# The last 2 MB of down weights in three column parts, and a final norm in two column halves, in a streamed mixture-of-experts block

## The chip, the cores and the metric

One core of a Trainium2 chip runs the whole program. The metric is the device time of one execution in microseconds (us). TensorE (PE) multiplies; its weight loads stand as PEld. VectorE (DVE) and ScalarE (ACT) do the elementwise work, GpSimd (POOL) little, and SyncE (SP) issues nearly all DMAs. Matrix products land in PSUM, which has eight banks of 512 fp32 columns; everything else lives in SBUF.

## What is computed

One encoder layer on 256 tokens of width 1024: attention and a pooling mixer, a residual, then a feed-forward layer of 32 experts of which each token takes four, a residual, and a final RMS norm. The change touches only the end of it:

```python
def expert_ffn(xb, e, w_gate_up, b_gate_up, w_down, b_down):
    gu = xb @ w_gate_up[e] + b_gate_up[e]
    gate = jnp.minimum(gu[:, :D_FF], SWIGLU_LIMIT)
    up = jnp.clip(gu[:, D_FF:], -SWIGLU_LIMIT, SWIGLU_LIMIT)
    h = (up + 1.0) * gate * jax.nn.sigmoid(SWIGLU_ALPHA * gate)
    return h @ w_down[e] + b_down[e]
...
    out = jax.ops.segment_sum(y_rows, stok, num_segments=n_tok)
...
def rms_norm(x, g):
    xf = x.astype(jnp.float32)
    y = xf * lax.rsqrt(jnp.mean(xf * xf, axis=-1, keepdims=True) + NORM_EPS)
    return (y * g.astype(jnp.float32)).astype(x.dtype)
...
        x = x + moe_ffn(h2, w_router[layer], b_router[layer], w_gate_up[layer],
                        b_gate_up[layer], w_down[layer], b_down[layer])
    return rms_norm(x, final_norm_g)
```

All of it is fp32. The weights of the 32 experts are 403 MB and are read once.

## The kernel before

**Streaming.** An expert's weights are twelve chunks of 1 MB: eight of gate and up weights (chunk k holds 128 rows of the model width, 2 x 1024 columns) and four of down weights (chunk c holds two steps f = 2c and 2c+1 of 128 hidden rows each, 1024 output columns). SP loads them, mostly two chunks per DMA, into 16 slots of `ring` and a few other places. SP's program order is the order of the loads, and a load waits until `chunks_used` says that its slot is free. The last expert's four down chunks are loaded by four DMAs of 1 MB each (line 521).

**One expert.** Each expert has up to 64 token slots. `down_step` takes one down chunk: for each of its two steps f, two matmuls multiply the hidden rows (stationary, 128 rows by 64 columns) with the first and the second 512 output columns (`down_w`, half 0 and 1). The two halves go to partitions 0 to 63 and 64 to 127 of one PSUM bank, so that they use different columns of the array and run side by side. Each fp32 matmul is two MATMUL instructions in the trace. Afterwards ACT and DVE copy the two halves to `wide`, and `combine` multiplies a scatter matrix with them and adds to `acc`, four banks: token tile 0 or 1 (`tt`) by column half.

**The end.** `last_pair` on PE does the last two experts, 30 and 31. Its last lines are: four down chunks of expert 30; then four of expert 31 into bank `BM`, with `combine_one(0, (0,))` (expert 30's rows for token tile 0) ahead of the third; then `combine_one(0, (1,))`, and `combine_one(1)` (expert 31, both tiles), which waits for the two copies of `BM` (lines 812 and 1225). Then the final norm: ACT squares all 1024 columns of a tile with a running sum (line 819) and takes the root (822); DVE has one multiplication ahead of that (1334), takes the inverse (1329) and multiplies sum, inverse and gain in one instruction out of PSUM (1337 for tile 0, 1340 for half of tile 1); ACT does the other half of tile 1 (825). Three DMAs write the result (524, 526, 828). Nothing is scheduled by a planner: each engine's order is the order of the code, and semaphores join them.

## Time and profile before

| what | us |
|---|---|
| median of 3 runs | 1028.36 (1028.3 to 1029.08) |
| the profiled execution, first to last instruction (span) | 1026.2 |
| PE busy | 978.7 (95%) |
| DVE busy | 215.3 (21%) |
| ACT busy | 104.8 (10%) |
| HBM read | 417.10 MB, 407 GB/s over the span |

The span is 2.2 us shorter than the median of the runs; what lies around the first and the last instruction makes up the rest. A busy PE is not a PE at its peak: the ends of matmuls are modelled, and successive ones overlap by some 0.16 us. The granted clock of PE is full (1.00, the level of 2.4 GHz) in every stretch quoted below up to the last matmul.

### The profile page before, as it was taken

The page shows a single profiled execution, that of the slowest core. Times are in us where ns is not written, and L with a number is a line of the kernel's source. Part 1 is how long each engine was busy: PE and PEld are TensorE (multiplying, and loading weights), DVE is VectorE, ACT ScalarE, POOL GpSimd, SP SyncE. Part 2 cuts the span into 40 slices and gives each one's busy share as a digit, 9 for nine tenths or more (in the row PEclk, how much of TensorE's full clock was granted, in tenths as well). Part 3 has the DMA queues.
Part 4 walks back from the last instruction along what each step waited for, and adds up shares of the span by engine and source line. Part 5 has one row for each costly group of instructions (what it writes and reads, how often), then busy time and mean ns, then how long its engine had stood idle before and what let it go on. Part 6 is the DMA issues. An engine that isn't in the chain of part 4 may idle for free.

```text
span 1026.2 us, 11169 instructions
## 1 busy us (share of the span) xinstructions
PE 978.7 (95%) x4610; PEld 418.4 (41%) x4610; DVE 215.3 (21%) x472; ACT 104.8 (10%) x181; POOL 8.5 (1%) x27
## 2 busy tenths in 40 slices
PE   9999999999999999899999999999999989898996
PEld 7685534343434333333434343433334333332432
DVE  2234423121121211121212112121112121120121
ACT  2251200000000000000000000000000000000102
POOL 0010000000000000000000000000000000000000
PEclk9999999999999999999999999999999999999999
DMA  9967799999999999999999999999999999999995
GB/s 337 420 274 291 266 383 427 429 428 429 428 429 429 429 429 427 428 427 426 429 429 429 429 429 429 427 429 429 428 428 429 428 427 429 429 429 427 427 426 215
DMA packets 35392, 418.51 MB, mean 408 GB/s; under 512 B 4364, under 2 KB 5032, under 8 KB 10152
## 3 DMA queue, kind: packets, MB, share of 16 engines
q1 hardware_dynamic: 33584, 417.09, 96.7%
q10 hardware_dynamic: 1784, 1.08, 0.4%
q8 instruction: 18, 0.29, 0.1%
q14 instruction: 6, 0.05, 0.0%
HBM read 417.10 MB, written 1.05 MB: 407 GB/s over the span
## 4 chain that ended last, share of the span: by engine, by line
PE 69%; DMA 25%; DVE 3%; issue 2%; ACT 1%; SPq 0%; DVEq 0%; ACTq 0%
PE bank L1349 56%; DMA ring<-in_w_gate_up_dram 13%; PE acc L1349 12%; DMA ring<-in_w_down_dram 12%; DVE area L1160 1%; DVE area L1157 1%; PE bank L1751 1%; DVE area L1096 1%; DMA ring<-in_w_in_dram 1%; ACT wpool L745 1%; DVE sel L858 0%; DVE area L1164 0%; ACT late L819 0%; PE bank L1582 0%; DVE masks L1073 0%
## 5 line engine op out<-in xcount | busy, mean ns | idle before, releaser
L1349 PE MATMUL bank<-ring,area 128*64 128x512 f32 (+1 forms) x1832 | 411.5, 594 | 13.4 <-DMA ring<-in_w_gate_up_dram 13.4
L1349 PEld LDWEIGHTS bank<-ring,area 128*64 128x64 f32 (+1 forms) x1832 | 132.1, 138 | 283.9 <-issue 254.1
L1349 PE MATMUL bank<-ring,wpool 128*64 128x512 f32 x864 | 192.3, 596 | 11.4 <-DMA ring<-in_w_down_dram 6.6
L1154 DVE TENSOR_SCALAR area<-bank 128x512 f32<-128x512 f32 x31 | 21.4, 692 | 444.2 <-PE bank L1349 444.2
L1349 PEld LDWEIGHTS bank<-ring,wpool 128*64 128x64 f32 x864 | 59.8, 137 | 123.9 <-issue 107.9
L741 ACT ACTIVATE bank<-area 128x512 f32<-128x512 f32 x32 | 19.2, 602 | 495.2 <-DVE area L1154 495.2
L1349 PE MATMUL bank<-masks,xres 128*128 128x128 f32 x492 | 66.0, 287 | 2.1 <-DVE masks L1073 0.3
L1349 PEld LDWEIGHTS bank<-masks,xres 128*128 128x128 f32 x492 | 60.4, 196 | 17.7 <-issue 16.6
L1178 DVE COPY wide<-bank 64x512 f32<-64x512 f32 x30 | 20.8, 694 | 198.9 <-PE bank L1349 192.6
L1349 PE MATMUL acc<-wide,masks 128*128 128x512 f32 x120 | 55.5, 606 | 0.0
L1349 PE MATMUL bank<-area 128*64 128x512 f32 (+2 forms) x228 | 47.0, 559 | 0.6 <-DVE area L931 0.5
L750 ACT ACTIVATE wide<-bank 64x512 f32<-64x512 f32 x30 | 17.7, 589 | 243.0 <-PE bank L1349 243.0
L1349 PE MATMUL bank<-bias,sel 64*128 64x512 f32 x124 | 36.9, 641 | 0.0
L1349 PEld LDWEIGHTS acc<-wide,masks 128*128 128x128 f32 x120 | 21.6, 190 | 33.7 <-issue 33.7
L1751 PE MATMUL bank<-ident,area 128*128 128x128 f32 x128 | 22.2, 296 | 10.8 <-DVE area L1164 10.8
L1349 PE MATMUL acc<-area,ring 128*128 128x256 f32 x128 | 28.3, 381 | 0.5 <-DMA ring<-in_w_in_dram 0.5
L1349 PEld LDWEIGHTS bank<-area 128*64 128x64 f32 x228 | 15.5, 137 | 31.6 <-issue 29.4
L1751 PEld LDWEIGHTS bank<-ident,area 128*128 128x128 f32 x128 | 19.0, 206 | 22.9 <-DVE area L1164 17.6
L1096 DVE TENSOR_TENSOR area<-bank,vecT 128x512 f32<-128x512 f32 x30 | 20.7, 688 | 34.3 <-PE bank L1349 34.3
L745 ACT ACTIVATE wpool<-bank 128x512 f32<-128x512 f32 x30 | 17.9, 597 | 79.1 <-PE bank L1751 79.0
L1349 PEld LDWEIGHTS acc<-area,ring 128*128 128x128 f32 x128 | 24.1, 190 | 3.9 <-DVE area L873 0.7
L1349 PE MATMUL acc<-ring,area 128*64 128x512 f32 (+2 forms) x80 | 24.0, 576 | 0.1
(195 smaller groups left out, 429.1 us busy)
## 6 DMA issues: line engine op xcount, KB each, us to landing
ring<-in_w_gate_up_dram SPq DMA_DIRECT2D x113, 2048.0 KB, 24.5
ring<-in_w_down_dram SPq DMA_DIRECT2D x54, 2048.0 KB, 25.6
area<-in_w_gate_up_dram SPq DMA_DIRECT2D x13, 2048.0 KB, 18.9
late<-in_w_down_dram SPq DMA_DIRECT2D x5, 2048.0 KB, 17.2
ring<-in_w_down_dram SPq DMA_DIRECT2D x6, 1024.0 KB, 41.9
ring<-in_w_in_dram SPq DMA_DIRECT2D x8, 512.0 KB, 9.9
ring<-in_w_in_dram SPq DMA_DIRECT2D x4, 1024.0 KB, 17.1
ring<-in_w_out_dram SPq DMA_DIRECT2D x4, 1024.0 KB, 15.7
```

The costliest lines, as they stand in the source:

```text
L741: a.activation(BG[:], gatec, ACT.Sigmoid, scale=ALPHA).then_inc(sig_ok, 1)
L745: a.activation(dst, BG[:].rearrange("p (j t) -> p j t", j=4), ACT.Copy).then_inc(hT_c, 1)
L750: a.activation(ypair[lo:lo + SLOTS, 0:HALF], BY[0:SLOTS, :], ACT.Copy).then_inc(y_lo, 1)
L1096: v.tensor_tensor(xT[:, 4 * kh:4 * kh + 4, :], src[:].rearrange("p (k t) -> p k t", k=4), G2[:, 4 * kh:4 * kh + 4].unsqueeze(2).to_broadca ...
L1154: v.tensor_scalar(gatec, gbank[:], LIMIT, None, ALU.min).then_inc(gc, 1)
L1157: v.tensor_scalar(upc, ubank[:], LIMIT, -LIMIT, ALU.min, ALU.max).then_inc(uc, 1)
L1160: v.scalar_tensor_tensor(out=upc, in0=upc, scalar=1.0, in1=gatec, op0=ALU.add, op1=ALU.mult).then_inc(tm, 1)
L1178: v.tensor_copy(ypair[lo:lo + SLOTS, HALF:D], BY[SLOTS:P, :]).then_inc(y_hi, 1)
L1349: return t.matmul(o, l, r, start=start, stop=stop, skip_group_check=True)
L1751: m = t.transpose(BG[:, j * P:(j + 1) * P], upc[:, j::4], ident[:])
```

## The change

Five things change.

1. **Woven columns.** Half 0 and half 1 of the output columns are no longer columns 0 to 511 and 512 to 1023: blocks of 128 columns alternate between the halves (`woven`). Then any run of 256 neighbouring output columns holds 128 of each half. All down products of all experts read their weights so (`down_w`), and the residual and `b_down` are laid out to match. `banked` is the matching view of `acc`.
2. **Three column parts.** The last two chunks of expert 31 (2 MB) come as three DMAs: all 512 rows of output columns 0 to 511, then 512 to 767, then 768 to 1023 (`LAST_PARTS`: 2, 1 and 1 blocks per half). Each part has a PSUM bank of its own (`part_bank`: `BM`, `BU`, `BG`), and `last_part` finishes a part as soon as its columns are there. The first two chunks are multiplied part by part too (`whole_step`).
3. **Copies by part.** The three parts are copied to `wide` one by one, all 128 partitions at once: ACT the first and third, DVE the second.
4. **Combine in pieces.** Expert 31 is added for the first two blocks of each half, then, after the third part, for the last two blocks one by one.
5. **The norm in halves.** The squares are summed over the first and the second two blocks of each half (`early_squares`, `late_squares`); the gain is multiplied in by DVE out of PSUM in four instructions (`gained`), and the inverse afterwards in SBUF (`finished`). PE waits for `fsq` and `fmul` before it writes the last blocks, since the early squares and products read the same four banks.

```diff
+    LAST_PARTS = [(0, 2), (2, 1), (3, 1)]
...
+        def woven(v, lo=0, n=4):
+
+            return v.rearrange("p (q g c) -> p g q c", g=2, c=P)[:, :, lo:lo + n, :]
...
         def down_w(slot, s, half):
-            lo = s * D + half * HALF
-            return place(slot)[:, lo:lo + HALF]
+            return woven(place(slot)[:, s * D:(s + 1) * D])[:, half]
...
+                elif m > LAST_SINGLE:
+                    sp.wait_ge(chunks_used, base + m + 2 - RING)
+                    for n, (lo, w) in enumerate(LAST_PARTS):
+                        src = rows_of(NE - 1, c, 2)[:, :, 2 * P * lo:2 * P * (lo + w)]
...
+            def early_squares():
+
+                for tt in range(TT):
+                    act.wait_ge(sum_ok, tt + 1)
+                    if tt == 1:
+                        act.wait_ge(fmul, 1)
+                    a.activation(squares[tt], banked(acc[:, tt, :], 0, 2), ACT.Square,
+                                 accum_out=stat[:, 8 + tt:9 + tt]).then_inc(fsq, 1)
+                act.wait_ge(fsq, 2)
+                a.activation(stat[:, 12:14], stat[:, 8:10], ACT.Copy, scale=1.0 / D, bias=EPS).then_inc(fsq, 1)
...
+            def gained(tt, lo=0):
+
+                dve.wait_ge(gain_c, 2)
+                dve.wait_ge(sum_ok, tt + lo + 1)
+                if lo or tt == 0:
+                    dve.wait_ge(fsq, (4, 2)[tt] if lo else 1)
+                v.tensor_tensor(woven(xn[:, tt, :], lo, 2), banked(acc[:, tt, :], lo, 2), woven(fgrow, lo, 2),
+                                ALU.mult).then_inc(fmul, 1)
...
+            def part_step(n, f, slot):
+
+                lo, w = LAST_PARTS[n]
+                for hf in range(2):
+                    m = mm(part_bank(n, slice(hf * SLOTS, (hf + 1) * SLOTS)),
+                           hid31[:, f % 4, f // 4 * SLOTS:(f // 4 + 1) * SLOTS],
+                           down_w(slot, f % 2, hf)[:, lo:lo + w, :], start=(f == 0), stop=(f == KF - 1))
+                return m
```

**PE at the end of the program**, from the last expert's first down chunk on (`late` holds its hidden rows and the scatter matrices, `wide` the copied outputs, `acc` the sums). Before:

```order
568 L1349 MATMUL bank<-ring,late 64x512 [waits chunk_in2,hT_c,info_c]
569 L1349 MATMUL bank<-ring,late 64x512 x3
570 L1349 MATMUL bank<-ring,late 64x512 [waits last_in0]
571 L1349 MATMUL bank<-ring,late 64x512 x3
572 L1349 MATMUL acc<-wide,late 128x512 [waits y30,scat_ok]
573 L1349 MATMUL acc<-wide,late 128x512
574 L1349 MATMUL bank<-ring,late 64x512 [waits chunk_in4]
575 L1349 MATMUL bank<-ring,late 64x512 x3
576 L1349 MATMUL bank<-ring,late 64x512 [waits last_in1]
577 L1349 MATMUL bank<-ring,late 64x512 x3
578 L1349 MATMUL acc<-wide,late 128x512 [waits y30,scat_ok]
580 L1349 MATMUL acc<-wide,late 128x512 [waits y31,scat_ok]
```

Now, from the last two chunks on:

```order
580 L1407 MATMUL acc<-wide,late 128x512 x2
581 L1407 MATMUL bank<-ring,late 64x256 [waits chunk_in4]
582 L1407 MATMUL bank<-ring,late 64x256 x7
583 L1407 MATMUL bank<-ring,late 64x128 [waits last_in1]
584 L1407 MATMUL bank<-ring,late 64x128 x7
585 L1407 MATMUL acc<-wide,late 128x256 [waits y31]
586 L1407 MATMUL acc<-wide,late 128x256 x3
587 L1407 MATMUL bank<-ring,late 64x128 [waits last_in2]
588 L1407 MATMUL bank<-ring,late 64x128 x7
589 L1407 MATMUL acc<-wide,late 128x128 [waits fmul,fsq,y31]
590 L1407 MATMUL acc<-wide,late 128x128 x3
591 L1407 MATMUL acc<-wide,late 128x128 [waits y31]
```

The products and the sums now alternate four times instead of twice, expert 30's sum for tile 1 has moved ahead of the last two chunks, and the sums for the last blocks wait for `fsq` and `fmul`.

**ACT at the same place** (`stat` holds sums and roots). Before:

```order
137 L810 ACTIVATE wide<-bank 64x512 [waits chunks_used]
138 L812 ACTIVATE wide<-bank 64x512 [waits chunks_used]
139 L790 UNCONDITIONAL_BRANCH
140 L819 ACTIVATE late,stat<-acc 128x1024 [waits sum_ok]
141 L822 ACTIVATE stat<-stat 128x1 [waits fsq]
142 L819 ACTIVATE late,stat<-acc 128x1024 [waits fmul,sum_ok]
```

Now:

```order
145 L862 ACTIVATE wide<-bank 128x256 [waits part_ok]
146 L791 ACTIVATE area,stat<-acc 128x512 [waits sum_ok]
147 L791 ACTIVATE area,stat<-acc 128x512 [waits fmul,sum_ok]
148 L794 ACTIVATE stat<-stat 128x2 [waits fsq]
149 L865 ACTIVATE wide<-bank 128x128 [waits part_ok]
150 L801 ACTIVATE area,stat<-acc 128x512 [waits fmul,sum_ok]
151 L804 ACTIVATE stat<-stat 128x1 [waits fsq]
152 L801 ACTIVATE area,stat<-acc 128x512 [waits fmul,sum_ok]
```

The copy of the third part stands in ACT's queue behind both early squares, and the second of those waits for DVE's first product.

## Rows read from the trace of the kernel before

**Rows 1.** The page: chain that ended last, shares of the span by engine.
```profile
PE 69%; DMA 25%; DVE 3%; issue 2%; ACT 1%; SPq 0%; DVEq 0%; ACTq 0%
```

**Rows 2.** The page: instruction groups, busy us, mean ns | idle before, what ended it.
```profile
L1349 PE MATMUL bank<-ring,area 128*64 128x512 f32 (+1 forms) x1832 | 411.5, 594 | 13.4 <-DMA ring<-in_w_gate_up_dram 13.4
...
L1349 PE MATMUL bank<-ring,wpool 128*64 128x512 f32 x864 | 192.3, 596 | 11.4 <-DMA ring<-in_w_down_dram 6.6
```

**Rows 3.** The chain's last pieces in order of time: start us, us, what.
```profile
962.18 41.94 DMA ring<-in_w_down_dram
...
1004.17 7.09 PE bank L1349 x32
```

**Rows 4.** Timeline of the end: start us, us, engine, line, operation [idle before <- releaser].
```profile
1007.65 3.60 PE L1349 MATMUL bank<-ring,late 128*64 128x512 f32 x16
...
1011.18 1.13 PE L1349 MATMUL acc<-wide,late 64*128 64x512 f32 x4
...
1012.24 3.74 PE L1349 MATMUL bank<-ring,late 128*64 128x512 f32 x16
...
1014.04 0.20 PEld L1349 LDWEIGHTS bank<-ring,late 128*64 128x64 f32 x4 [0.75 <-DMA ring<-in_w_down_dram]
...
1015.91 2.95 PE L1349 MATMUL acc<-wide,late 64*128 64x512 f32 x12
...
1016.03 0.69 DVE L1225 COPY wide<-bank 64x512 f32<-64x512 f32 x1 [7.47 <-PE bank L1349]
1016.84 0.33 PEld L1349 LDWEIGHTS acc<-wide,late 64*128 64x128 f32 x4 [0.63 <-issue]
...
1018.97 0.69 DVE L1334 TENSOR_TENSOR xres<-acc,late 128x512 f32<-128x512 f32 x1 [2.24 <-PE acc L1349]
...
1021.07 0.35 SPq L524 DMA_DIRECT2D out_dram<-late  x1
...
1021.42 0.75 DVE L1340 SCALAR_TENSOR_TENSOR late<-acc,stat,late 128x512 f32<-128x512 f32 x1
...
1022.21 0.76 SPq L526 DMA_DIRECT2D out_dram<-late  x1
```

**Rows 5.** Timeline of PE in the front, same columns: narrower matmuls.
```profile
55.39 7.07 PE L1349 MATMUL bank<-area,ring 128*128 128x256 f32 x32
62.40 1.52 PE L1349 MATMUL bank<-area 128*64 128x256 f32 x16
63.84 0.49 PE L1349 MATMUL acc<-area 64*128 64x256 f32 x2
```

**Rows 6.** Timeline of PE later: 16 matmuls of 128 columns.
```profile
953.08 2.05 PE L1349 MATMUL bank<-masks,xres 128*128 128x128 f32 x16
```

**Rows 7.** Stretches: bounds, us, busy by engine, granted clock, DMA share, GB/s.
```profile
10.00:12.00 2.00, 2.00 (x11) 1.77 (x10) 0.90 (x4) 1.32 (x3) 0.00 (x0) 1.00 1.02 412
16.00:24.00 8.00, 8.00 (x38) 6.81 (x38) 0.17 (x1) 0.00 (x0) 0.00 (x0) 1.00 1.07 365
```

**Rows 8.** DMA issues: engine, count, KB each, us from issue to landing.
```profile
out_dram<-late SPq DMA_DIRECT2D x1, 256.0 KB, 3.6
```

**Rows 9.** DVE and ACT groups by shape: busy us, mean ns | idle before.
```profile
L1065 DVE TENSOR_SCALAR masks<-masks,stat 128x128 f32<-128x128 f32 x28 | 6.8, 284 | 0.5
...
L1190 DVE TENSOR_SCALAR late<-iota,rank 128x64 f32<-128x64 f32 x8 | 1.4, 248 | 0.0
...
L1337 DVE SCALAR_TENSOR_TENSOR late<-acc,stat,late 128x1024 f32<-128x1024 f32 x1 | 1.3, 1283 | 0.0
...
L1329 DVE RECIPROCAL stat<-stat 128x1 f32<-128x1 f32 x2 | 0.3, 158 | 0.2 <-ACT stat L822 0.2
```

**Rows 10.** ACT groups by shape, same columns.
```profile
L597 ACT ACTIVATE area<-bank,vecT 128x128 f32<-128x128 f32 x8 | 2.2, 382 | 2.5 <-DVE vecT L867 2.5
...
L819 ACT ACTIVATE late<-acc 128x1024 f32<-128x1024 f32 x2 | 2.0, 1023 | 1.7 <-PE acc L1349 1.4 <-DVE xres L1334 0.3
...
L707 ACT ACTIVATE stat<-stat 128x1 f32<-128x1 f32 x1 | 0.2, 203 | 0.0
```

More of the change, by code:

```diff
@@ L201, in ylast, with part_bank, y31_part, banked @@
         def ylast(r, half):
-            c = HALF * (r ^ half)
-            return wide[half * SLOTS:(half + 1) * SLOTS, c:c + HALF]
+            return wide[half * SLOTS:(half + 1) * SLOTS, r * HALF:(r + 1) * HALF]
+        def woven(v, lo=0, n=4):
+            return v.rearrange("p (q g c) -> p g q c", g=2, c=P)[:, :, lo:lo + n, :]
+        def part_bank(n, rows=slice(0, P)):
+            lo, w = LAST_PARTS[n]
+            return (BM, BU, BG)[n][rows, lo * P:(lo + w) * P]
+        def y31_part(n):
+            lo, w = LAST_PARTS[n]
+            return wide[:, HALF + lo * P:HALF + (lo + w) * P]
+        def banked(v, lo=0, n=4):
+            return v.rearrange("p (g q c) -> p g q c", g=2, c=P)[:, :, lo:lo + n, :]
+        squares = [banked(part(1024 + HALF * tt, HALF), 0, 2) for tt in range(TT)]
         hidT_all = wide[:].rearrange("p (a b) -> p a b", a=KF)
@@ L757, in fast_expert, with late_squares @@
                 rows_out((e + 1) * PER_EXPERT, r)
+            def early_squares():
[7 more added lines that the diff above has]
+                a.activation(stat[:, 12:14], stat[:, 8:10], ACT.Copy, scale=1.0 / D, bias=EPS).then_inc(fsq, 1)
+            def late_squares():
+                for tt in range(TT):
+                    act.wait_ge(sum_ok, tt + 3)
+                    act.wait_ge(fmul, tt + 2)
+                    a.activation(squares[tt], banked(acc[:, tt, :], 2, 2), ACT.Square,
+                                 accum_out=stat[:, 4 + tt:5 + tt]).then_inc(fsq, 1)
+                    act.wait_ge(fsq, tt + 4)
+                    a.activation(stat[:, 10 + tt:11 + tt], stat[:, 4 + tt:5 + tt], ACT.Sqrt, scale=1.0 / D,
+                                 bias=stat[:, 12 + tt:13 + tt]).then_inc(frt, 1)
             with act.If(crowded):
@@ L789, in _ @@
                 a.activation(stat[:, 15:16], epsc[:], ACT.Sqrt).then_inc(warm, 1)
+                early_squares()
+                late_squares()
             with act.Else():
@@ L1290, in _ @@
                     for hf in range(2):
-                        rows = xres[:, tt, hf * HALF:(hf + 1) * HALF]
-                        v.tensor_tensor(rows, rows, bank[2 * tt + hf], ALU.add).then_inc(n_acc, 1)
+                        rows = woven(xres[:, tt, :])[:, hf]
+                        v.tensor_tensor(rows, rows, bank[2 * tt + hf].rearrange("p (q c) -> p q c", c=P),
+                                        ALU.add).then_inc(n_acc, 1)
                 with dve.Fori(0, NE) as e:
@@ L1306, in _ @@
                         for hf in range(2):
+                            rows = woven(xres[:, tt, :])[:, hf]
                             v.scalar_tensor_tensor(
-                                out=xres[:, tt, hf * HALF:(hf + 1) * HALF], in0=bank[5 + hf][:],
-                                scalar=gate[:, tt, bass.ds(e, 1)],
-                                in1=xres[:, tt, hf * HALF:(hf + 1) * HALF], op0=ALU.mult,
+                                out=rows, in0=bank[5 + hf].rearrange("p (q c) -> p q c", c=P),
+                                scalar=gate[:, tt, bass.ds(e, 1)], in1=rows, op0=ALU.mult,
                                 op1=ALU.add).then_inc(n_acc, 1)
@@ L1325, in _, with finished @@
                 last_pair()
-            def final_inverse(tt):
+            def finished(tt):
                 dve.wait_ge(frt, tt + 1)
@@ L1330, in final_inverse @@
                 dve.wait_ge(finv, tt + 1)
[L1332 to L1341 removed]
+                lo = HALF * tt
+                v.tensor_scalar(xn[:, tt, lo:D], xn[:, tt, lo:D], stat[:, 10 + tt:11 + tt], None,
+                                ALU.mult).then_inc(fin, 1)
+            gained(1, 2)
+            gained(0, 2)
+            dve.wait_ge(fmul, 4)
+            finished(0)
+            finished(1)
         @block.tensor
@@ L1881, in last_pair @@
                 pe.wait_ge(hT_c, e + 2)
-                for c in range(DOWN_CHUNKS):
-                    if c == 2:
-                        combine_one(0, (0,))
-                    down_step(c, last_slot(1, UP_CHUNKS + c), hid31, BM)
-                combine_one(0, (1,))
-                combine_one(1)
+                whole_step(0, last_slot(1, UP_CHUNKS))
+                pe.wait_ge(scat_ok, NE // 2)
+                pe.wait_ge(y30, 2)
+                combine_one(0, (0,))
+                whole_step(1, last_slot(1, UP_CHUNKS + 1))
+                combine_one(0, (1,))
+                slot = chunk_wait(NLOOP - 1, ring_at[1, UP_CHUNKS + 2], "ring")
+                last_part(0, slot)
+                pe.wait_ge(last_in[1], 16)
+                last_part(1, slot)
+                pe.wait_ge(y31, 1)
+                combine_one(1, range(TT), 0, 2, sum_ok)
+                pe.wait_ge(last_in[2], 16)
+                last_part(2, slot)
+                pe.wait_ge(y31, 2)
+                pe.wait_ge(fsq, 2)
+                pe.wait_ge(fmul, 2)
+                combine_one(1, range(TT), 2, 1)
+                pe.wait_ge(y31, 3)
+                combine_one(1, range(TT), 3, 1, sum_ok)
             def fast_expert(i, r, q, stage, last=False):
```

92 lines of the change are left out of this document (49 added, 43 removed).

## Prediction

> **What bounds the kernel now.** I read four views, from the whole to the end. First the chain that ended last: 69% of the span goes through PE and 25% through DMA [rows 1], so weight streaming and products are close to balance. Then the instruction groups: PE's waits that a weight DMA ended sum to 13.4 us in front of gate and up chunks and 6.6 us in front of down chunks [rows 2], about 2% of the span. Before the last two experts the loads set the pace, and what happens to PE there by a few per cent is covered. Third, the chain's last pieces: after 41.94 us of DMA the last piece that a load delays starts at 1004.17, and from there PE runs for 7.09 us on its own [rows 3]. Fourth, the timeline of the end [rows 4]: 16 matmuls, a visit to the sums (4), 16 matmuls, a visit (12), with no gap that is longer than a change of operands. The last chunk's weights came at 1014.04, the moment when PE had finished the chunk before it. So load and PE end together, and **from 1004 on the path is PE's work, then the norm, then the store**. The change splits the waiting for the last 2 MB; but that waiting is not there in the profile. What it costs in PE's changeovers and in new waits counts.
>
> **Prices of PE.** Two matmuls side by side take one slot. A 512-column slot takes 0.43 us: 16 matmuls, 8 slots, in 3.60 less the last one's overlap of 0.16 [rows 4]. A 256-column slot takes (7.07 - 0.16) / 32 = 0.216 [rows 5]. For 128 columns there are two rows: the group at 62.40 has four slots of 256 and four of 128 columns and the next shape starts 1.44 later [rows 5], which leaves (1.44 - 0.86 - 0.14 for the changeover) / 4 = 0.11; the later group gives (2.05 - 0.16) / 16 = 0.118 [rows 6]. I take 0.11, since that shape (128 rows by 64 stationary columns) is the one that the parts use, and keep 0.118 for the range. So narrow slots cost in proportion to their columns: a step f in three parts is 0.43 + 4 x 0.11 = 0.87, where it was 0.86. A visit to the sums has a fixed price: eight slots from 1007.65 end at 1011.09, the visit starts at 1011.18 and ends at 1012.24, 1.15 us for two slots of 0.43. That is 0.3 on top of the slots [rows 4].
>
> **The woven columns** change no count. Every down product now streams four runs of 128 columns instead of 512 in a row. I take nothing for it: the runs are still 512 bytes. If it cost something, 20 us of DMA waits [rows 2] cover it up to the last two experts; behind them it would show. The residual and `b_down` in woven order are one-off work at the front beside loads: nothing.
>
> **The loads.** Part 0 consists of runs of 2 KB, parts 1 and 2 of 1 KB. The stretch with 2 KB runs moved 365 GB/s, the one with 4 KB runs in DMAs of 512 KB 412 [rows 7]. Counting back from 1014.04 at 412 GB/s, the chunk before the last two landed at about 1009. Part 0 (1.05 MB at 365) then lands near 1012. For 1 KB runs no row stands here; between 412 and half of 365 GB/s parts 1 and 2 take 1.3 to 2.9 us each, and land by 1013.3 to 1014.9 and 1014.6 to 1017.8. PE comes to them at 1013.5, 1015.2 and 1017.2 (below). So the loads stay hidden but for 0.6 us at the worst end, and that lies inside a longer wait that follows. The three DMAs are issued some 40 us ahead, so their issue costs nothing; behind them on SP stand only the stores.
>
> What the loads look like by the notes: the Trainium skill, DMA: Bandwidth & Descriptors, section Bandwidth, asks for DMAs of at least 1 MiB and gives 341 GB/s for 1 MB, which speaks against parts of 512 KB. Taken at its word, each part would lose its start-up time again. The stretch with queued DMAs of 512 KB, 412 GB/s, does not agree.
>
> **PE's new order**, from 1007.65. Whole step, 2 x 0.87, to 1009.4. Sum of tile 0, 0.86 + 0.3, to 1010.55. Second whole step to 1012.3. Sum of tile 1 to 1013.45. Part 0, eight slots of 0.216, to 1015.2. Part 1, eight of 0.11, to 1016.05; ACT has copied part 0 by then. Sum of the first two blocks, 4 x 0.216 + 0.3, to 1017.2. Part 2 to 1018.1. Without waits the last sums, 8 x 0.11 + 0.3, would end at 1019.3. Before, the last slot ended 0.16 before 1015.91 + 2.95, at 1018.7 [rows 4]. So two more visits (0.6) are the whole of it.
>
> **The new wait.** PE may not write the last blocks before both early squares and both products are read out. The sum of tile 1 is seen 0.27 us after its slot ends (1018.86 - 0.16 to 1018.97 [rows 4]): 1017.5. DVE's product is 0.69, as the one at 1018.97, to 1018.2; ACT's second square waits for it, and takes half of 1.02 plus some 0.19 for reading the sum, 0.70, to 1018.95 [rows 10]. PE starts 0.12 after a release (copy end 1016.72, PE 1016.84 [rows 4]): 1019.05. That is **0.95 us of waiting** on PE, and nothing but the last sums is queued behind it. On ACT the copy of part 2 stands behind that square and a 0.2 us instruction; with 0.3 to 0.38 for it (0.382 is a 128-column row with a scale [rows 10]) it ends at 1019.55, seen at 1019.65, just as PE needs it for the last block. Last sums: 0.2 + 4 x 0.11, then 4 x 0.11, to 1020.15, seen at 1020.4. Before it was 1018.97: **1.45 us later**.
>
> The reason for that wait is told by the Trainium skill too (PSUM — Partial Sum Buffer, section PSUM bank collisions raise a hardware error): two engines may not touch one bank's partitions at once, whatever the columns. It speaks against halving by columns within a bank. Were it not so, the sum would be 0.95 less; no run shows it here.
>
> **The norm after it.** DVE now has: two products of 512 columns (0.69 each), inverse 0.16, 1024 columns scaled in SBUF, inverse, 512 columns scaled. In-place scaling out of SBUF costs 284 ns for 128 columns and 248 for 64 [rows 9], 0.56 ns per column; 1024 take 0.79 and 512 take 0.50. With 0.25 for hand-overs the sum is 0.69 x 2 + 0.32 + 0.79 + 0.50 + 0.2 = 3.2. Before, from 1018.97 to the end of line 1340 at 1022.17, it was also 3.2 [rows 4]. The squares run beside it. So **halving the norm gives nothing back on DVE**: the squares got shorter, the products are new.
>
> **The store.** The last DMA of the result is issued at 1020.4 + 3.2, 1023.6, against 1022.21, and lands 3.6 later [rows 8]. The first comes later by 1.8, at 1022.9 instead of 1021.07 [rows 4], since it now waits for two products more; so the 1 MB leaves in a shorter time, and the end moves by 1.4 to 1.8. I take 1.5. The sum: + 0.6 (visits) + 0.95 (wait) - 0.1 (rounding of the slots) + 0.05 (store) = 1.5. Against the span of 1026.2 that is 1027.7, and against the median, 2.2 above the span, **1029.9**. This is 0.15% more, less than the 0.2% that a measurement of this kernel can tell from no change (1026.3 to 1030.4 counts as the same).
>
> **Rivals.**
> *Scaling at the old rate (slower).* If DVE's scaling of 1024 and 512 columns takes 1.28 and 0.75 as lines 1337 and 1340 did [rows 4, 9], the tail grows by 0.49 + 0.25: 1030.6. For it: those two are the only rows of this length with a scalar per partition; against it the two short rows out of SBUF. It decides from about 0.55 us on.
> *Woven columns slow PE (slower).* If runs of 128 columns cost a tenth more per down product, the twelve steps after 1004 (10.4 us) grow by 1.0: 1030.9. Earlier, a tenth of 31 experts' down work (6.9 us each) is 21 us, the size of the cover. No row has such runs; narrow matmuls at their full rate [rows 5] speak against it.
> *Parts late.* A lone store of 256 KB took 3.6 us from issue to landing [rows 8]; if each small part cost even 2.9 us in turn, part 2 came at 1017.8, which the wait covers; at 3.6 each it is 1019.2, which puts its end to 1020.1 and adds 1.1: 1031.0. The 412 GB/s [rows 7] speak against it.
> *The loads lag more than here (gain).* If the last MB often lands later than in this profile by x, the kernel before pays x, the new one only what exceeds 2 us. It would need x = 3.5 us to be faster by 0.2%; the runs before spread by 0.8. With x = 2: 1027.9, against a kernel before of 1028.4.
>
> That the change doesn't do what it says is excluded by the order of the instructions.
>
> **How the numbers follow.** Forecast 0.68 (1029.2 to 1030.6: 0.118 per slot adds 0.3, a wait or a hand-over 0.4 either way), of which 0.08 lies above 1030.4; scaling 0.10, woven 0.05, parts 0.04, all slower; lag 0.13, of which 0.04 is faster. So faster 0.04, same 0.69, slower 0.27. The range takes in most of the lag and of the two slower cases: 1028.7 to 1030.9.
>
> **What would show it.** In the profile after: part products at 0.11 us per slot; a gap on PE of about 1 us before the last 128-column sums, ended by ACT's square; the last sum near 1020.2; scaling of 1024 columns near 0.8 us; parts landed before PE asks. I am wrong if PE waits for a part, if the gap is missing, or if pieces before 1004 moved.

## The result, and the profile after

The changed kernel takes **1030.42 us** (median of 13 runs, 1029.9 to 1031.15), the kernel before 1028.02 in the same comparison (13 runs, 1027.13 to 1029.08). The ratio is 1.0023, with a 95% interval from 1.0016 to 1.003: 2.4 us slower, at the edge of the 0.2% that was called measurable, which the interval takes in. The prediction had 1029.9 with a range of 1028.7 to 1030.9. So the time lies in the range, in its upper half; whether it is still "within 0.2%", the likeliest case, these runs do not decide. The profiled execution took 1029.97 with a span of 1028.2, 2.0 more than the span before; those 2.0 us are what the views can explain.

The page of the kernel after: the chain that ended last by engine, and the two groups that answer to [rows 2].

```profile
PE 71%; DMA 22%; DVE 3%; issue 2%; ACT 1%; SPq 0%; DVEq 0%; ACTq 0%
...
L1407 PE MATMUL bank<-ring,area 128*64 128x512 f32 (+1 forms) x1832 | 411.1, 594 | 12.9 <-DMA ring<-in_w_gate_up_dram 12.9
...
L1407 PE MATMUL bank<-ring,wpool 128*64 128x512 f32 x864 | 194.5, 601 | 9.5 <-ACT wpool L771 4.8
```

Nothing moved in the long middle: the waits for gate and up chunks are 12.9 us where they were 13.4, and the streaming products have the same 594 ns. The down products' 601 ns against 596 is no sign of the woven columns: over the whole record the six kernels with plain columns give 596 to 600 ns, the six with woven ones 595 to 601. The chain's last pieces (start us, us, what) answer to [rows 3]:

```profile
963.69 40.28 DMA ring<-in_w_down_dram
...
1004.02 5.39 PE bank L1407 x40
```

The last piece of work that a load delays starts at 1004.02, where it was 1004.17. So in these executions the two kernels enter the last 22 us together, and the whole difference is made there. The timeline of that stretch (start us, us, engine, line, operation, idle before and who ended it):

```profile
1007.50 1.91 PE L1407 MATMUL bank<-ring,late 128*64 128x256 f32 x24
...
1013.34 2.82 PE L1407 MATMUL bank<-ring,late 128*64 128x256 f32 x32
...
1016.09 1.14 PE L1407 MATMUL acc<-wide,late 64*128 64x256 f32 x8
...
1017.16 1.09 PE L1407 MATMUL bank<-ring,late 128*64 128x128 f32 x16
...
1018.13 0.60 ACT L791 ACTIVATE area<-acc 128x512 f32<-128x512 f32 x1 [0.60 <-DVE late L1265]
...
1018.92 1.16 PE L1407 MATMUL acc<-wide,late 64*128 64x128 f32 x16 [0.67 <-ACT area L791]
1018.96 0.26 ACT L865 ACTIVATE wide<-bank 128x128 f32<-128x128 f32 x1
...
1020.17 1.29 DVE L1265 TENSOR_TENSOR late<-acc,late 128x512 f32<-128x512 f32 x2 [1.54 <-PE acc L1407]
...
1021.70 0.75 DVE L1392 TENSOR_SCALAR late<-late,stat 128x1024 f32<-128x1024 f32 x1
...
1022.48 0.36 SPq L550 DMA_DIRECT2D out_dram<-late  x1
1022.56 0.72 ACT L870 ACTIVATE late<-late,stat 128x512 f32<-128x512 f32 x1 [0.58 <-DVE stat L1389]
1022.56 0.48 DVE L1392 TENSOR_SCALAR late<-late,stat 128x512 f32<-128x512 f32 x1
1023.07 0.34 SPq L552 DMA_DIRECT2D out_dram<-late  x1
1023.31 0.38 ACTq L872 DMA_DIRECT2D out_dram<-late  x1
```

PE walks through the parts with no wait for a load. The one wait is the predicted one: part 2 is finished at 1018.1, and the last sums start at 1018.92 when ACT's second early square (1018.13, itself released by DVE's product) is over. From there the sums are seen at 1020.17 instead of 1018.97 [rows 4], and the last store is issued at 1023.31 instead of 1022.21, 1.1 us later. The span is 2.0 us longer. **So, counted from the last issue, 0.9 us were lost after the last instruction that computes anything**, in the store. Its three DMAs (engine, KB, us from issue to landing):

```profile
out_dram<-late SPq DMA_DIRECT2D x1, 512.0 KB, 3.5
out_dram<-late SPq DMA_DIRECT2D x1, 256.0 KB, 3.3
out_dram<-late ACTq DMA_DIRECT2D x1, 256.0 KB, 4.5
```

The last one took 4.5 us, where the last one before took 3.6 [rows 8]. The stretches of the end tell why. After (bounds, us, busy by engine, granted clock, DMA share of 16 engines, GB/s):

```profile
1024.30:1025.30 1.00, 0.00 (x0) 0.00 (x0) 0.00 (x0) 0.00 (x0) 0.00 (x0) 0.50 0.96 369
1025.30:1026.30 1.00, 0.00 (x0) 0.00 (x0) 0.00 (x0) 0.00 (x0) 0.00 (x0) 0.50 0.79 289
1026.30:1027.40 1.10, 0.00 (x0) 0.00 (x0) 0.00 (x0) 0.00 (x0) 0.00 (x0) 0.50 0.06 24
```

The same stretches of the kernel before:

```profile
1022.90:1023.90 1.00, 0.00 (x0) 0.00 (x0) 0.00 (x0) 0.00 (x0) 0.00 (x0) 0.50 0.97 375
1023.90:1024.70 0.80, 0.00 (x0) 0.00 (x0) 0.00 (x0) 0.00 (x0) 0.00 (x0) 0.50 0.86 330
1024.70:1025.40 0.70, 0.00 (x0) 0.00 (x0) 0.00 (x0) 0.00 (x0) 0.00 (x0) 0.50 0.06 23
```

The store flows at some 370 to 390 GB/s and then has a thin end in which the share is 0.06, that is one engine of sixteen. It is 1.1 us long after and 0.7 before. One engine has been held up by about that much, and in both kernels there is a candidate. The DMA queues of the kernel after between 1023.2 and 1024.5 (queue, kind: packets, MB, share of 16 engines) have this one beside the store's:

```profile
q8 instruction: 1, 0.02, 5.6%
```

The kernel before has it between 1021.2 and 1022.4:

```profile
q8 instruction: 1, 0.02, 5.5%
```

This one packet of 0.02 MB occupies one engine for about 1.1 us (5.6% of sixteen engines over 1.3 us is 1.16). After, it runs from 1023.30 to 1024.46, wholly on the store, which begins to flow at about 1023.3; before, from 1021.31 to 1022.36, half of it ahead of the store's flow, which began at about 1021.9. The theory to test: **this is PE's code, fetched when PE jumps over the code of its other branch at the end of the program; PE now reaches that jump later in relation to the store, and so the fetch lies on the store.** The rival: the store is slow because its three pieces now leave within 0.83 us of each other (1022.48 to 1023.31) and not within 1.14.

### The profile page after: what moved, and what is told of

It reads as the page before. It is cut to its first block, busy times and chain, and to the rows that moved or that the text cites. A ratio compares the mean times of both kernels' runs of the same rounds, so it can differ in the third digit from the quotient of the medians.

```text
span 1028.2 us, 11346 instructions
## 1 busy us (share of the span) xinstructions
PE 981.6 (95%) x4690; PEld 424.3 (41%) x4690; DVE 216.0 (21%) x475; ACT 105.5 (10%) x187; POOL 8.5 (1%) x27
## 4 chain that ended last, share of the span: by engine, by line
PE 71%; DMA 22%; DVE 3%; issue 2%; ACT 1%; SPq 0%; DVEq 0%; ACTq 0%
PE bank L1407 58%; DMA ring<-in_w_gate_up_dram 13%; PE acc L1407 12%; DMA ring<-in_w_down_dram 9%; DVE area L1204 1%; DVE area L1201 1%; DVE area L1140 1%; PE bank L1812 1%; ACT wpool L771 1%; DMA xres<-in_x_dram 0%; DVE sel L902 0%; PE bank L1438 0%; DVE late L1265 0%; PE bank L1640 0%; DVE area L917 0%
## 5 line engine op out<-in xcount | busy, mean ns | idle before, releaser
L1407 PE MATMUL bank<-ring,area 128*64 128x512 f32 (+1 forms) x1832 | 411.1, 594 | 12.9 <-DMA ring<-in_w_gate_up_dram 12.9
L1407 PE MATMUL bank<-ring,wpool 128*64 128x512 f32 x864 | 194.5, 601 | 9.5 <-ACT wpool L771 4.8
```

What stands on the lines that cost most here:

```text
L1407: return t.matmul(o, l, r, start=start, stop=stop, skip_group_check=True)
```

## The experiments

All runs are compared with runs of the kernel before on the same chip. A useful measure besides the time is the **tail**: from the start of PE's last visit to the sums to the end of the span. It is 10.3 us before (1015.91 to 1026.2) and 9.3 after (1018.92 to 1028.2).

**Woven columns alone.** The views of weights, residual, `b_down` and norm are woven. In the norm this splits tile 0's multiplication into two instructions, and tile 1's two stores wait for both of its halves; the rest is as before:

```diff
         def down_w(slot, s, half):
-            lo = s * D + half * HALF
-            return place(slot)[:, lo:lo + HALF]
+            return woven(place(slot)[:, s * D:(s + 1) * D])[:, half]
```

> The kernel before with the woven columns alone: all down products read four runs of 128 columns, loads, copies, sums and their order as before. The norm keeps its order; its multiplication of tile 0 is split by bank (two of 512 columns instead of one of 1024, 0.75 each), and tile 1's two stores wait for both of its halves. Theory (weaving is free, the cost sits in the visits, the wait and the store): down slots stay at 0.43 us, the last sum stays near 1018.9, time 0 to 0.3 us above the kernel before. Rival (woven reads slow PE): down slots of 0.45 us or more, DMA waits in front of down chunks shrink over the whole program, last sum at 1019.7 or later, time 0.8 us or more above.

Measured: 1028.21 us against 1028.21, ratio 1.0001 (0.9992 to 1.001), span 1026.2 as before. The groups of PE from 1004 on (busy us, mean ns) show the woven products:

```profile
L1363 PE MATMUL bank<-ring,late 128*64 128x512 f32 x32 | 7.3, 598 | 0.0
```

It is 598 ns a record, and 599 for the plain ones in the same stretch before. From the piece at 1004 to the last visit PE takes 11.74 us in both (1004.32 to 1016.06; before 1004.17 to 1015.91). Weaving costs PE nothing, and the rival that it slows PE is out. That the whole times are equal is in part luck: the first store is issued 2.24 us after the last sum and not 2.10, and the store is held up less at its end (table below).

**Three parts, without the early norm.** The loads and products by part as in the change, the copies by part, but one visit to the sums at the end, and the norm as before:

```diff
+                last_part(0, slot)
+                pe.wait_ge(last_in[1], 16)
+                last_part(1, slot)
+                pe.wait_ge(last_in[2], 16)
+                last_part(2, slot)
+                pe.wait_ge(y31, 1)
+                combine_one(1, range(TT), 0, 2)
+                pe.wait_ge(y31, 3)
+                combine_one(1, range(TT), 2, 2, sum_ok)
```

> The changed kernel without the early sums and without the norm in halves: woven columns, three loads, three parts, three copies, then expert 31's sums in one visit (eight slots of 256 columns) and the norm of the kernel before (as in e1). Theory: PE never waits for a part, one visit more than before (0.3 us), part 2 leaves its copy to hide behind the first four slots; last sum near 1019.2, time 0.3 to 0.7 us above the kernel before. Rival (the loads in parts are the cost): PE waits for part 1 or 2, or the last landing is past 1016, and the time is 1.5 us or more above. Rival (the author's gain is in the parts): the time is below the kernel before by 0.5 us or more.

Measured: 1028.81, ratio 1.0006 (0.9997 to 1.0014), span 1026.5. The timeline of its end:

```profile
1013.51 3.69 PE L1390 MATMUL bank<-ring,late 128*64 128x256 f32 x48
...
1017.13 2.00 PE L1390 MATMUL acc<-wide,late 64*128 64x256 f32 x16
```

PE runs through all three parts in one row without a wait for a load, and the last sum is seen at 1019.25, 0.28 later than before. The parts are nearly free, and their loads are hidden, as predicted. The time is 0.6 above the kernel before, inside the 0.3 to 0.7 expected, though its interval takes in no change.

**Four visits, the old norm, no wait.** The changed kernel without the squares and products of the first half, so that PE's last sums need not wait for them; the whole squares and the gain come after the last sums, as before:

```diff
-                combine_one(1, range(TT), 0, 2, sum_ok)
+                combine_one(1, range(TT), 0, 2)
...
-                pe.wait_ge(fsq, 2)
-                pe.wait_ge(fmul, 2)
```

> The changed kernel with its order of parts and sums (four visits), but with the norm of the kernel before, so that nothing reads the sums early and PE's wait for the early squares and products is gone. Theory: last sum near 1019.4 (0.7 earlier than in the changed kernel), then the norm of before; time 0.6 to 1.1 us above the kernel before, so about 1.3 to 1.8 below the changed one. Rival (the visits are the cost, not the wait and what follows): 2 us or more above the kernel before.

Measured: 1030.17, ratio 1.002 (1.001 to 1.0029), span 1027.6. That is a miss: 2.0 above the kernel before is far more than the 0.6 to 1.1 expected, about where the rival stood (the visits are the cost: 2 or more), and hardly less than the changed kernel's 2.4. Its timeline:

```profile
1018.14 1.16 PE L1391 MATMUL acc<-wide,late 64*128 64x128 f32 x16
...
1019.12 1.02 ACT L791 ACTIVATE late<-acc 128x1024 f32<-128x1024 f32 x1 [0.59 <-PE acc L1391]
1019.42 0.69 DVE L1370 TENSOR_TENSOR xres<-acc,late 128x512 f32<-128x512 f32 x1 [2.89 <-PE acc L1391]
...
1020.80 1.41 DVE L1375 SCALAR_TENSOR_TENSOR late<-acc,stat,late 128x512 f32<-128x512 f32 x2
...
1023.11 1.11 SPq L552 DMA_DIRECT2D out_dram<-late  x1
```

The wait is gone and the last sums start 0.78 earlier (1018.14 against 1018.92): so much is the wait worth. But the last store is issued at 1023.15 against 1023.31. In between the old norm took 3.64 us (1019.42 to 1023.06) where it took 3.2 before. The reason is in the second row: the sums of tile 0 and of tile 1 now come almost together (1019.1 and 1019.4; before at 1018.04 and 1018.97), so that the squares of tile 0 no longer run ahead of the last sum; 0.13 of the 0.44 is tile 0's multiplication in two instructions (1.41 against 1.28). So it is not the visits alone: the last sum is 0.45 later than before, the old norm behind it 0.44 longer. **With sums that come in pieces the halved norm is worth 0.8 us to DVE's end** (3.64 against 2.87). Up to the issue of the first store it is worth 0.5 (2.31 us after the last sum in the changed kernel, 1020.17 to 1022.48; 2.81 here, 1019.42 to 1022.23), and the table below shows that this is what counts: it does not quite pay for the wait of 0.78 that it causes.

**All three stores together.** The kernel before, with the first store held back until the tile behind it is done as well:

```diff
-            sp.wait_ge(fin, 1)
+            sp.wait_ge(fin, 2)
```

> The kernel before with the store of token tile 0 held back until the last multiplication is done, so that all three stores start together; nothing else differs. Theory A (packing the stores together is what made the changed kernel's end move 0.9 us more than its last multiplication did): the end moves by 0.9 us or more. Theory B (it is the 16 KB instruction transfer, which in the changed kernel lies on the first store and in the kernel before is half over when that store starts): here the transfer is over before the first store's packets, the stores drain without a straggling engine, and the time is 0.2 to 0.6 us above the kernel before.

Measured: 1028.48, ratio 1.0004 (0.9995 to 1.0013), span 1026.4. The three stores are issued within 0.43 us, the first 0.9 later than before (1021.92 against 1021.07). The fetch was over at 1022.25 here, before the store flowed, and there is no stretch at 0.06:

```profile
1024.80:1025.60 0.80, 0.00 (x0) 0.00 (x0) 0.00 (x0) 0.00 (x0) 0.00 (x0) 0.50 0.88 323
1025.60:1026.40 0.80, 0.00 (x0) 0.00 (x0) 0.00 (x0) 0.00 (x0) 0.00 (x0) 0.50 0.00 0
```

The time alone (0.2 to 0.3 lost) does not decide against the rival, because this run differs in two things: it packs the stores and it has no fetch on them. The flow does: 1 MB went out in 2.82 us (1022.80 to 1025.62) with the tightest packing of all runs, where the kernel before took 3.46 (1021.92 to 1025.38). Tight packing makes the store no slower; what this run pays is that the first piece leaves later.

**PE kept from its jump.** The kernel before, with matmuls behind the last sums into two banks that nobody reads any more; five rounds in the first run, ten in the second:

```diff
                 combine_one(1)
+                for _ in range(5):
+                    for hf in range(2):
+                        mm((BG, BU)[hf][:], scat_one[1][hf * SLOTS:(hf + 1) * SLOTS, 0:P], ylast(1, hf))
```

> The kernel before, with ten more matmuls of 512 columns (five slots of 0.43 us, 2.15 us in all) on PE after its last sums, into two banks that nobody reads any more. Neither the last sums nor the norm nor the issue of the stores waits for them. Theory (the code lies on the store): PE reaches its jump 2.15 us later, the second transfer of code moves to about 1023.5 to 1024.5, whole onto the store, and the end moves by 0.5 to 1.0 us although the stores are issued when they were (1021.07, 1022.18, 1022.21). Rival (only the issue of the stores counts): 0.0 plus or minus 0.2.

> The same with twenty matmuls, 4.3 us. Theory (the code lies on the store): the second transfer comes at about 1025.6, behind the bulk of the store (over by 1024.7 in the kernel before); now the first one, at about 1022.3 to 1023.3, lies on it: the last store lands 0.3 to 0.9 us later than before, and the end of the program, which has to wait for PE's own end, may move by up to 1.5. Rival (only the issue of the stores counts, and PE's end is not in the path): 0.0 plus or minus 0.2; rival (PE's end is the path): 0.3 + 2.15 above the run with ten.

Measured: 1029.34 for the first, ratio 1.0014 (1.0005 to 1.0024), span 1027.1; 1030.38 for the second, ratio 1.0021 (1.0011 to 1.003), span 1031.4 in a profiled execution that was 3 us above its median. First the run with five rounds. PE's extra work in its timeline:

```profile
1018.57 4.49 PE L1349 MATMUL bank<-wide,late 64*128 64x512 f32 x20
```

Its last store among the DMA issues:

```profile
out_dram<-late SPq DMA_DIRECT2D x1, 256.0 KB, 4.5
```

And the stretch in which its flow ends:

```profile
1024.80:1026.20 1.40, 0.00 (x0) 0.00 (x0) 0.00 (x0) 0.00 (x0) 0.00 (x0) 1.00 0.06 20
```

The ten matmuls are twenty records and took 4.3 us and not 2.15: the trace lists each matmul of the code as two records, and the expectation (and the prediction, where it speaks of two matmuls side by side) took the records for instructions. The prices per slot of 512 columns are not touched by that. The fetch came at 1023.44 to 1024.53, where it was expected: 2.1 us later for 4.3 us of work. So the fetch does not follow the end of PE's work by a fixed time (2.4 us behind it before, 0.4 here); that the jump is taken while matmuls are still queued would explain it, but is only argued. The stores were issued at 1020.98, 1022.09 and 1022.11, a tenth earlier than before, and still the end came 0.9 later: the last store took 4.5 us, as in the changed kernel, and one engine of sixteen is left over for 1.4 us. Now ten rounds, PE's extra work in the timeline:

```profile
1022.36 8.78 PE L1349 MATMUL bank<-wide,late 64*128 64x512 f32 x40
```

And the last store:

```profile
out_dram<-late SPq DMA_DIRECT2D x1, 256.0 KB, 3.3
```

PE works through the whole store here, and no fetch lies on it: one is over at 1022.72, the flow runs from 1025.62 to 1028.66, and the next fetch comes from 1028.67, with PE still at work. The store takes 3.3 again; the fetch that was expected to lie on it does not. So it is not a busy PE that slows the store but the fetch. The end of this run is PE's own (1022.36 + 8.78 = 1031.1, span 1031.4): for so much work the last rival, that PE's end is the path, is right, though the median is 1.0 above the run with five rounds and not 2.15.

**PE's jump moved to the start.** The two branches change places, in the changed kernel and in the one before, so that PE runs off the end and jumps at the beginning instead:

```diff
-            with pe.If(roomy):
-                first_pair()
...
-            with pe.Else():
+            with pe.If(crowded):
...
+            with pe.Else():
+                first_pair()
```

> The changed kernel; PE's two branches only change places, so that PE runs off the end of the branch that it takes and no longer jumps over the other one at the end. Theory (a transfer of PE's code lies on the store): in the changed kernel two transfers of some 16 KB on the queue that the profile names instruction follow PE's jump at the end, and the second (1023.30 to 1024.46) holds one of the 16 DMA engines while the store runs; the last store landed 4.5 us after its issue. Without the jump neither is there, the last store lands 3.4 to 3.7 us after its issue, and the time is 0.6 to 1.1 us below the changed kernel: 1.3 to 1.8 us above the kernel before. Rival (the store is slow because its three pieces leave within 0.83 us of each other): the same 4.5 us, and 2.2 to 2.4 us above the kernel before. A stall at PE's new jump at its start, near 85 us, would show there and add up to 3 us if the loads do not cover it.

> The kernel before, with PE's two branches in the other order as in the experiment above. There the second transfer of code lies at 1021.31 to 1022.36, half before the store's flow starts at 1021.92. Theory (the code lies on the store): the store ends 0.2 to 0.5 us earlier, and the time is 0.2 to 0.5 us below the kernel before. Rival: no difference, 0.0 plus or minus 0.2.

Measured: 1034.66 for the changed kernel so built, ratio 1.0056 (1.0039 to 1.0073); 1032.75 for the one before, ratio 1.0041 (1.0028 to 1.0053). As times both are misses, since the jump costs more at its new place. The changed kernel so built, first PE's longest wait between 115 and 160 us (us in total, times, longest):

```profile
PE acc L1407 <- issue: 3.1, 1, 3.1
```

The stretch around it:

```profile
120.00:160.00 40.00, 36.85 (x182) 14.85 (x180) 7.91 (x24) 2.48 (x3) 0.00 (x0) 0.91 0.82 308
```

And the last store:

```profile
out_dram<-late ACTq DMA_DIRECT2D x1, 256.0 KB, 3.2
```

PE stands for 3.1 us (before 124.7, not near 85 as expected), its granted clock falls to 0.91 in that stretch, and the loads move 308 GB/s; with the jump at the end PE is busy for all 40.00 us there, at 1.00 and 373. In the kernel before with the branches exchanged PE stands for 2.8 us. This is lost for good. But the end behaves as the theory says: the last store takes 3.2 us instead of 4.5, and in the kernel before 2.9 instead of 3.6. The tail is 8.0 us (1026.00 to 1034.0) instead of 9.3 in the changed kernel, and 9.6 (1020.63 to 1030.2) instead of 10.3 in the one before.

**PE's jump moved to the middle.** The branch is split: the first stretch up to the loop over pairs, the other branch's code, and the rest under a second test. PE jumps near 450 us:

```diff
-                with pe.Fori(0, NLOOP - 1) as i:
-                    fast_body(i)
-                fast_body(NLOOP - 1, 2, True)
-                last_pair()
             with pe.Else():
...
+            with pe.If(roomy):
+                with pe.Fori(0, NLOOP - 1) as i:
+                    fast_body(i)
+                fast_body(NLOOP - 1, 2, True)
+                last_pair()
```

> The kernel before, with PE's branch split in two: the first stretch (to the end of the loop over pairs, some 450 us) stays where it was, then comes the other branch's code, then the rest under a second test of the same flag. PE jumps over the other branch's code in the middle of the steady stretch, where the loads set the pace with some 24 us of them queued, and no longer at the end. Theory (code lies on the store): no transfer on the queue named instruction between the last sums and the end, or only one before the store; the last store lands 2.7 to 3.0 us after its issue instead of 3.6, and the time is 0.3 to 0.8 us below the kernel before. A stall of PE of 3 us near 450 us is made up by the slack against the loads. Rival (the code is not what stretches the store): 0.0 plus or minus 0.2. Second rival (the stall in the middle is not made up): 1 to 3 us above.

> The changed kernel with the same split of PE's branch. Theory (code lies on the store): the last store lands 3.2 to 3.5 us after its issue instead of 4.5, and the time is 0.9 to 1.4 us below the changed kernel, so 1.0 to 1.5 above the kernel before (with its jump at the end) and 1.4 to 2.0 above that kernel with the same split: what is left is then the later last sum (1.2) less what the norm gives back (0.3) and the more tightly packed store. Rival (the pieces of the store are packed too tightly): 2.2 to 2.4 above the kernel before.

Measured: 1029.31 for the kernel before so built, ratio 1.001 (1.0001 to 1.0019), span 1027.9; 1030.32 for the changed one, ratio 1.0017 (1.0008 to 1.0026), span 1029.0. The kernel before with the split, PE's longest wait between 430 and 480 us:

```profile
PE bank L1349 <- issue: 3.2, 1, 3.2
```

Its stretches, two behind that wait and two at the end:

```profile
458.00:462.00 4.00, 4.00 (x14) 0.87 (x12) 0.00 (x0) 0.00 (x0) 0.00 (x0) 0.61 0.97 406
462.00:466.00 4.00, 4.00 (x22) 1.37 (x20) 0.00 (x0) 0.00 (x0) 0.00 (x0) 1.00 0.55 147
...
1026.30:1027.10 0.80, 0.00 (x0) 0.00 (x0) 0.00 (x0) 0.00 (x0) 0.00 (x0) 0.50 0.87 323
1027.10:1027.90 0.80, 0.00 (x0) 0.00 (x0) 0.00 (x0) 0.00 (x0) 0.00 (x0) 0.50 0.00 0
```

The stretches at the end of the changed kernel with the split:

```profile
1027.40:1028.20 0.80, 0.00 (x0) 0.00 (x0) 0.00 (x0) 0.00 (x0) 0.00 (x0) 0.50 0.97 353
1028.20:1029.00 0.80, 0.00 (x0) 0.00 (x0) 0.00 (x0) 0.00 (x0) 0.00 (x0) 0.50 0.00 0
```

The times are misses for both kernels, 1.2 above the kernel before instead of 0.3 to 0.8 below it, and 2.2 above it instead of 1.0 to 1.5, because the stall (3.2 us, 2.8 in the changed kernel) is not made up (the second rival): behind it PE's granted clock is 0.61 for 4 us, so that it works at less than its rate on top of the stall, and the loads drop to 147 GB/s from 462 to 466 (from 460 to 480 they moved 428 in the kernel before). But the store ends at full width (0.87 and 0.97 of the engines busy to the last, 0.00 after it), the last piece lands 2.9 us after its issue in the one and 3.2 in the other, the stretch at 0.06 is gone from both, and the tails are 9.6 us (1018.29 to 1027.9) and 8.0 (1021.02 to 1029.0), the same as with the branches exchanged. Two ways to take the jump away from the end thus agree: **the fetch costs the kernel before 0.7 us and the changed kernel 1.3**, which is also about the length of the stretches at 0.06 (0.7 and 1.1). In the changed kernel no transfer of that queue is left at the end; in the kernel before one is left, ahead of the store (1022.30 to 1023.24 with the split, the flow starting at 1024.29). With the split in both, the two kernels are 1.0 apart by their medians and 1.1 by their spans, less than the 1.4 to 2.0 expected.

**What the end of the program follows.** The traces have more on the store than its thin end. The flow is the time from its first packet to the end of its last one:

| kernel | first to last issue, us | flow, us | fetch on the flow, us |
|---|---|---|---|
| before | 1.14 | 3.46 | 0.44 |
| changed | 0.83 | 4.06 | 1.13 |
| woven columns alone | 1.06 | 3.18 | 0.10 |
| four visits, old norm | 0.92 | 3.65 | 0.73 |
| before, five rounds of matmuls | 1.13 | 4.38 | 1.09 |
| before, three stores together | 0.43 | 2.82 | none |
| before, jump in the middle | 1.13 | 2.83 | none |
| changed, jump in the middle | 0.83 | 2.85 | none |

With the branches exchanged the flow is 2.85 (changed) and 2.82 (before). In all twelve profiled executions the first packet comes 0.84 to 0.88 us after the first issue. So without a fetch the 1 MB flows at full width from the first issue on, in the same time whether the three issues lie 0.43 or 1.13 us apart; in the two other runs with none or 0.01 us of a fetch on it, it takes 3.0, which stays open. A fetch on the flow adds 0.3 to 1.6 us, at least as long as it lies there; that the engine which ends last is the one that fetched is inferred from this, since the traces do not name the engines. The end of the program therefore follows **the issue of the first store and the fetch**, and not the issue of the last store.

The Trainium skill, Runtime: NRT & Kernel Launch, section Instruction fetch mechanics, says that an engine's sequencer fetches its code by DMA in blocks of 16 KiB, and that a taken branch to a target outside the blocks it holds waits for such a fetch. The packets of 0.02 MB and the stalls of 2.8 to 3.2 us where the jump was moved agree. The section calls the cost of crossing a block in order mostly hidden; at the end of this program it is not the engine's wait that costs, but the place of the block on one of the 16 engines of a store.

No version tried was faster than the kernel before. A jump with no stall at its place and no fetch on the store was not found; the gain in reach would be those 0.7 us.

## Why the prediction was right and wrong

**PE's order: right.** The products of the first two parts start at 1013.34 (1013.45 predicted), the sum of the first blocks at 1016.09 (1016.05), part 2 at 1017.16 (1017.2). Narrow slots cost by their columns: 0.87 us per f-step predicted, (1.91 - 0.16) / 2 = 0.88 measured.

**The loads: right.** No load ends a wait of PE behind 1004.7, in the change or in the run with the parts alone. The three parts landed at 1011.6, 1012.9 and 1014.3 (about 1012, 1013.3 to 1014.9 and 1014.6 to 1017.8 predicted), 1.34 us apart, which is 390 GB/s with runs of 1 KB; PE came to the last at 1017.16.

**The wait: right, a little smaller.** 0.8 us from the end of part 2 to the last sums instead of 0.95; the run without it started them 0.78 earlier. Its cause, ACT's second square behind DVE's product, is the one named. No run had the early reads and the last sums in one bank at a time, so what that would do is not shown.

**The copy of part 2: smaller.** It took 0.26 us instead of 0.30 to 0.38, and the last block did not have to wait for it. With both, the last sum is seen at 1020.17, 1.20 later than before, where 1.45 was predicted.

**The norm: a wrong step.** "Halving the norm gives nothing back on DVE" took 3.2 us; it took 2.87 (1020.17 to 1023.04). The scalings were right (0.75 and 0.48 against 0.79 and 0.50), so the rival of the old rate is out; but the hand-overs were counted at 0.2 (0.25 in the words beside the sum) while successive instructions of DVE overlap by some 0.08, as in the row of two products, 1.29 and not twice 0.69. That gave 0.3 back at DVE's end. At the first store's issue, which the end follows, nothing came back: it is 2.31 us behind the last sum and was 2.10, where the prediction's 1.8 less 1.45 make 0.35 more. More important is what the sum did not hold: against the old norm under the same four visits the halved one gains 0.8 at DVE's end and 0.5 at the first store.

**The last issue: another engine.** The prediction followed DVE and SP. With DVE's half of tile 1 down to 0.48, ACT's half (0.72, as it was before) ends last, at 1023.28, and the last store is ACT's, 1023.31. That is 0.24 after SP's. By the flow of the store it cost nothing, since the last issue is not what the end follows.

**The store: the term that was mis-sized.** It stood in the sum with 0.05, on the argument that the store's length stays; it grew by 0.9. About 0.6 of that is the fetch, which costs 1.3 now and 0.7 before. The other 0.3 is left without it as well (last issue to the end of the span 3.3 us in the kernel before with the split, 3.6 in the changed one); it is no slower store, but comes of counting from the last issue, which moved by 1.10, where the end follows the first, which moved by 1.41 (1022.48 against 1021.07). The prediction had seen that the first store moves more (1.8) and that the end lies between the two, and took a value near the lower end.

So the sum by the profiled executions is + 1.2 (last sum) + 0.2 (from there to the first store) + 0.6 (fetch) = 2.0. Without the fetch in either kernel it would be 3.0 later at the start of the last sums (1018.92 against 1015.91) less a tail that is 1.6 shorter (8.0 against 9.6): 1.4, close to the 1.5 of the prediction; the two kernels with the split are 1.0 apart by their medians. So the mechanism that was predicted is there with nearly its size, and a term of 0.6 is missing from it. That the time still lies in the range is owed to the room that the range had for other things, not to a term for this one. The remaining 0.4 of the medians' 2.4 cannot be assigned: the profiled execution was itself 0.45 below the median of its kernel, and the 13 runs spread by 1.3 in the changed kernel and by 2.0 in the one before.

**The rivals.** Woven products cost nothing; the parts never came late; that the loads lag more in other runs does not show in the result's comparison: the slowest of 13 before (1029.08) is below the fastest of 13 after (1029.9). None of the four held what happened, a transfer of another kind in the way of the store; the page of before lists the queue named instruction with 18 packets, and the prediction did not ask when they run.

## What to carry to other kernels

Where load and compute end together, as here, splitting the last load buys nothing, and what the split adds (visits to the sums, a wait between engines) has to be paid for. Follow the path to the last landing, not to the last issue: a store that flows at full width from its first piece ends by when that first piece leaves. Look for what else moves on the DMA engines in the last microseconds, by windows of a microsecond and by queue; a share of 1/16 at the end was one engine that had been held up.

## What the hardware showed that was not expected

- A jump of PE over another branch's code brings transfers of 0.02 MB onto the DMA engines, each 0.9 to 1.3 us on one of them. At the end of the program one prolonged a store of 1 MB by 0.7 to 1.3 us; placed earlier, the jump held PE for 2.8 to 3.2 us, and its granted clock was 0.91 and 0.96 in the 40 us around it where it stood near the start.
- Three stores of 1 MB together flowed in 2.82 to 2.85 us in five executions with no fetch on them, whether they were issued within 0.43 or 1.13 us, and the first packet came 0.84 to 0.88 us after the first issue.
- A stall of PE of 3.2 us in the steady middle, with loads that land some 24 us after their issue (the median of 2 MB pieces), was not absorbed: the granted clock was 0.61 in the 4 us behind it (between the levels of 2.4 and 1.2 GHz, 1.0 and 0.5), and then the loads fell to 147 GB/s for 4 us. Why the loads so far ahead do not cover it stays open.
